# Decay sums of a gated recurrence: two levels in one product of 256 columns, and the order of three engines redrawn

### What does this kernel compute?

```python
def _gla_scan(q, k, v, log_a, s0):
    ...
    def step(s, inp):
        qc, kc, vc, ac = inp
        bcum = jnp.cumsum(ac, axis=2)
        o_inter = jnp.einsum('bhtd,bhde->bhte', qc * jnp.exp(bcum), s)
        diff = bcum[:, :, :, None, :] - bcum[:, :, None, :, :]
        decay = jnp.exp(jnp.where(mask[:, :, None], diff, -jnp.inf))
        att = jnp.einsum('bhtd,bhsd,bhtsd->bhts', qc, kc, decay)
        o_intra = jnp.einsum('bhts,bhse->bhte', att, vc)
        b_last = bcum[:, :, -1:, :]
        s_new = jnp.exp(b_last[:, :, 0, :])[..., None] * s + jnp.einsum('bhsd,bhse->bhde', kc * jnp.exp(b_last - bcum), vc)
        return s_new, o_inter + o_intra
    ...

def _gla_bidirectional(ctx_in, lat_in):
    ...
    o_cf, s_f = _gla_scan(qc, kc, vc, lfc, s0)
    o_cb, s_b = _gla_scan(_flip(qc), _flip(kc), _flip(vc), _flip(lbc), s0)
    o_lf, _ = _gla_scan(ql, kl, vl, lfl, s_f)
    o_lb, _ = _gla_scan(_flip(ql), _flip(kl), _flip(vl), _flip(lbl), s_b)
    return o_lf + _flip(o_lb), o_cf + _flip(o_cb)
```

### What was edited?

Levels 0 and 1, 2 and 3, 4 and 5 are taken as pairs. One product of 256 columns gives the sums of both levels of a pair for one direction and one token tile, and a PSUM bank (0 or 1 in turn) holds one token tile of both levels, instead of two token tiles of one level. Its output lies in parts of 64 contiguous columns; the reordering into token order moves to ScalarE's write, with one exponential of 256 columns for each level of a tile. P2 is laid out by level, token tile and query or key, and VectorE multiplies with all tiles of a level in one instruction for each of queries and keys, once the exponentials of all tiles of the pair are there. Level 6 stays as it was, in a function of its own. The table of sums is reordered on the host to suit. The order of the three engines is redrawn around the pairs, and the wait of the outer products for the former head's gains moves to the products with the states.

```diff
--- before.py
+++ after.py
@@ -323,7 +323,7 @@
         RA = SPARE[0:2 * RANK + 1, 0:TOK]
         P1 = at(12288, 4 * TOK, "p (k d n) -> p k d n", k=2, d=2)
         LOGS = P1[:, 0, :, :]
-        P2 = at(14336, 4 * TOK, "p (l b k n) -> p l b k n", l=2, b=2, k=2)
+        P2 = at(14336, 4 * TOK, "p (l t k n) -> p l t k n", l=2, t=TT, k=2)
         LASTE = at(14336, TOK)
         LAST = at(14336 + TOK, TOK)
         STATE = at(16384, 6 * GDV, "p (d s v) -> p d s v", d=2, s=3)
@@ -726,14 +726,23 @@
                         last = nc.scalar.activation(P1[:, 0, d, :], bank[4 + d][:, :], ACT.Copy)
                     last.then_inc(g_kready, 1)
 
-                def gla_level(i, n):
-                    if n >= 2:
-                        act.wait_ge(g_level, (layer * GH + i) * (1 + len(LEVELS)) + n)
-                    if n == len(LEVELS) - 1:
-                        exps(LASTE[:, 0:tq], bank[0][:, 0:tq])
-                    else:
-                        for b in range(nb):
-                            exps(P2[:, n % 2, b, :, :], two(b if nb == 2 else n % 2))
+                def gla_pair(i, p, *which):
+                    if p:
+                        act.wait_ge(g_level, (layer * GH + i) * (1 + len(LEVELS)) + 2 * p + 1)
+                    for t in which:
+                        if t >= nq:
+                            continue
+                        act.wait_ge(g_diff, T.next(g_diff))
+                        for l in range(2):
+                            dst, src = P2[:, l, t, :, :].rearrange("p k n -> p (k n)"), bank[t % 2][:, l * 2 * P:(l + 1) * 2 * P]
+                            half = LEVELS[2 * p + l]
+                            last = nc.scalar.activation(dst.rearrange("p (m e x) -> p m e x", e=2, x=half),
+                                                        src.rearrange("p (e m x) -> p m e x", e=2, x=half), ACT.Exp)
+                        last.then_inc(g_exp, 1)
+
+                def gla_last(i):
+                    act.wait_ge(g_level, (layer * GH + i) * (1 + len(LEVELS)) + len(LEVELS) - 1)
+                    exps(LASTE[:, 0:tq], bank[0][:, 0:tq])
 
                 pieces = [n for n, _ in quads].index(f"gh{layer}")
                 steps0 = T.now(gemm_step)
@@ -762,41 +771,37 @@
                 next_hi(0, 0)
                 taken(0, 1)
                 gla_tiles(0, 1, 2, 3)
+                gla_pair(0, 0, 0, 1)
                 gla_turned()
-                gla_level(0, 0)
                 taken(0, 2)
                 next_hi(0, 1, 2)
-                gla_level(0, 1)
+                gla_pair(0, 0, 2, 3)
                 for i in range(GH - 1):
                     taken(i, 3)
                     next_hi(i, 3)
-                    gla_level(i, 2)
                     gla_abs()
-                    gla_level(i, 3)
+                    gla_pair(i, 1, 0, 1, 2, 3)
                     gla_logs()
-                    gla_level(i, 4)
                     taken(i + 1, 0)
                     next_hi(i + 1, 0)
-                    gla_level(i, 5)
-                    gla_level(i, 6)
+                    gla_pair(i, 2, 0, 1, 2, 3)
+                    taken(i + 1, 1)
+                    gla_last(i)
                     gla_tiles(0, 1, 2, 3)
-                    taken(i + 1, 1)
+                    gla_pair(i + 1, 0, 0, 1)
                     gla_turned()
-                    gla_level(i + 1, 0)
-                    gla_level(i + 1, 1)
+                    gla_pair(i + 1, 0, 2, 3)
                     taken(i + 1, 2)
                     next_hi(i + 1, 1, 2)
...
@@ -1528,10 +1533,12 @@
                             last = V.scalar_tensor_tensor(o, e, 0.5, x, ALU.mult, ALU.mult)
                         last.then_inc(g_pair, 1)
                         return
-                    dve.wait_ge(g_exp, T.next(g_exp, nb))
-                    e = P2[:, n % 2, 0:nb, :, :]
-                    V.tensor_tensor(e[:, :, 0, :], e[:, :, 0, :], q.rearrange("p (b n) -> p b n", b=nb), ALU.mult)
-                    V.tensor_tensor(e[:, :, 1, :], e[:, :, 1, :], key.rearrange("p (b n) -> p b n", b=nb), ALU.mult).then_inc(g_pair, 1)
+                    if n % 2 == 0:
+                        dve.wait_ge(g_exp, T.next(g_exp, nq))
+                    for k, x in ((0, q), (1, key)):
+                        e = P2[:, n % 2, 0:nq, k, :]
+                        last = V.tensor_tensor(e, e, x.rearrange("p (t n) -> p t n", n=P), ALU.mult)
+                    last.then_inc(g_pair, 1)
 
                 def gla_place(m):
 
@@ -1592,30 +1599,33 @@
                 lo(1)
                 gla_decays(0)
                 gla_keys(0)
+                lo(2)
                 gla_level(0, 0)
-                lo(2)
                 gla_level(1, 0)
                 for i in range(GH - 1):
                     gla_states()
                     lo(1)
                     gla_place(0)
+                    gla_min()
                     gla_place(1)
-                    gla_min()
-                    for n in range(2, 5):
-                        gla_level(n, i)
-                        gla_place(n)
+                    gla_place(2)
+                    gla_level(2, i)
+                    gla_level(3, i)
+                    gla_place(3)
+                    gla_place(4)
                     gla_decays(i + 1)
+                    lo(1)
+                    gla_level(4, i)
                     gla_level(5, i)
                     gla_place(5)
-                    lo(1)
+                    gla_place(6)
                     gla_level(6, i)
-                    gla_place(6)
                     gla_place(7)
                     gla_keys(i + 1)
                     gla_squares()
                     gla_roots()
+                    gla_rows()
                     gla_level(0, i + 1)
-                    gla_rows()
                     gla_level(1, i + 1)
                     gla_gains(i)
                     lo(2)
...
@@ -2256,28 +2268,26 @@
                             last = gla_sums(i, o, d, b % 2 * 2 + j, columns)
                         last.then_inc(g_diff, 1)
 
-                def gla_level(i, n):
-                    half = LEVELS[n]
-                    if n == len(LEVELS) - 1:
-                        exps_done(i, 4 + (5 if nb == 2 else 4) * nb + 1)
-                        for t in range(nq):
-                            for d in range(2):
-                                o = bank[0][:, t * P + d * P // 2:t * P + (d + 1) * P // 2]
-                                last = gla_sums(i, o, d, t, TRI[:, TRI_LAST + d * P // 2:TRI_LAST + (d + 1) * P // 2])
+                def gla_pair(i, p, *which):
+                    for t in which:
+                        if t >= nq:
+                            continue
+                        exps_done(i, 4 + p * nq + t - 1)
+                        for d in range(2):
+                            at0 = TRI_LEVEL + (2 * p + d) * 2 * P
+                            columns = TRI[:, at0:at0 + 2 * P].rearrange("p (l k n) -> p l k n", l=2, k=2)
+                            whole, first, apart = bank[t % 2][:, :], P // 2 * (1 - d), P // 2 * (1 + 2 * d)
+                            o = bass.AP(whole.tensor, whole.offset + first, [list(whole.ap[0]), [2 * P, 2], [apart, 2], [1, P // 2]])
+                            last = gla_sums(i, o, d, t, columns)
                         last.then_inc(g_diff, 1)
-                        return
-                    for b in range(nb):
-                        exps_done(i, 4 + (n - 1) * 2 + b + 1 if nb == 2 else 3 + n)
-                        whole = bank[b if nb == 2 else n % 2][:, :]
-                        for j in range(2):
-                            for d in range(2):
-                                at0 = TRI_LEVEL + (2 * n + d) * P
-                                columns = TRI[:, at0:at0 + P].rearrange("p (k b x) -> p k b x", k=2, x=half)
-
-                                q0, k0 = j * P + (1 - d) * half, S + j * P + d * half
-                                o = bass.AP(whole.tensor, whole.offset + q0, [list(whole.ap[0]), [k0 - q0, 2], [2 * half, P // (2 * half)], [1, half]])
-                                last = gla_sums(i, o, d, 2 * b + j, columns)
-                        last.then_inc(g_diff, 1)
+
+                def gla_last(i):
+                    exps_done(i, 4 + 3 * nq - 1)
+                    for t in range(nq):
+                        for d in range(2):
+                            o = bank[0][:, t * P + d * P // 2:t * P + (d + 1) * P // 2]
+                            last = gla_sums(i, o, d, t, TRI[:, TRI_LAST + d * P // 2:TRI_LAST + (d + 1) * P // 2])
+                    last.then_inc(g_diff, 1)
 
                 def gla_scores(m, i):
                     if m == 0:
@@ -2288,13 +2298,13 @@
                         pe.wait_ge(g_att, (layer * GH + i) * (1 + len(LEVELS)) + m - 1)
                     n = m - 1
                     for t in range(nq):
```

(92 more changed lines are left out.)

### What did one profiled run look like?

The page is one execution under the profiler, slowest core; times in us unless marked ns, Lnnn a source line. Parts: engine busy times, 40 slices in busy tenths (PEclk is TensorE's granted clock), DMA queues, the critical chain, the costliest instruction groups (busy, mean ns, idle before and its releaser), DMA issues.

```text
span 2427.5 us, 34541 instructions
## 1 busy us (share of the span) xinstructions
PE 2301.8 (95%) x13618; PEld 2029.9 (84%) x13618; DVE 1514.7 (62%) x2774; ACT 971.3 (40%) x1533; POOL 34.1 (1%) x37
## 2 busy tenths in 40 slices
PE   7899999999999999999978999999989989889997
PEld 6788888789889899978866888888879889759997
DVE  6879996779995466554354534653465665456665
ACT  5564454565444434332223321222245434234343
POOL 0000000000000000000000000000001000000000
PEclk9899998999998999999978999999999999899999
DMA  5347864347763311123310333333222224305552
GB/s 182 93 158 240 263 204 147 114 132 245 256 213 128 96 44 36 36 71 96 83 31 0 96 96 96 97 96 103 79 79 63 62 63 155 96 9 174 173 183 105
DMA packets 177240, 284.65 MB, mean 117 GB/s; under 512 B 9460, under 2 KB 66932, under 8 KB 176824
## 3 DMA queue, kind: packets, MB, share of 16 engines
q1 hardware_dynamic: 174976, 276.60, 36.7%
q10 hardware_dynamic: 2104, 5.85, 0.7%
HBM read 281.37 MB, written 1.05 MB: 116 GB/s over the span
## 4 chain that ended last, share of the span: by engine, by line
PE 75%; DVE 13%; DVEq 4%; ACT 4%; issue 3%; DMA 1%; ACTq 0%; SPq 0%
PE bank L1858 20%; PE bank L1859 20%; PE bank L1860 20%; DVE WLO L920 3%; PE bank L2063 1%; PE bank L2480 1%; PE bank L2236 1%; PE bank L2235 1%; PE bank L2500 1%; PE bank L2298 1%; DVEq L1336 1%; DMA RAW<-in_e_w_in 1%; DVE ARENA L1333 1%; ACT WHI L464 1%; PE bank L2322 1%
## 5 line engine op out<-in xcount | busy, mean ns | idle before, releaser
L920 DVE TENSOR_TENSOR WLO<-RAW,WHI 128x1024 fp32r<-128x1024 f32 (+2 forms) x500 | 582.4, 1171 | 510.0 <-ACT WHI L464 497.1
L464 ACT ACTIVATE WHI<-RAW 128x1024 fp32r<-128x1024 f32 (+2 forms) x500 | 506.8, 1017 | 904.1 <-PE bank L1860 865.0
L1858 PE MATMUL bank<-ATH,WHI 128*128 128x256 f32 (+1 forms) x2032 | 660.8, 325 | 8.5 <-DVE ARENA L1473 2.1
L1859 PE MATMUL bank<-ATL,WHI 128*128 128x256 f32 (+1 forms) x2032 | 653.9, 322 | 0.0
L1860 PE MATMUL bank<-ATH,WLO 128*128 128x256 f32 (+1 forms) x2032 | 653.8, 322 | 0.0
L1858 PEld LDWEIGHTS bank<-ATH,WHI 128*128 128x128 f32 x2032 | 388.8, 191 | 41.7 <-DVE ARENA L1586 2.3
L1860 PEld LDWEIGHTS bank<-ATH,WLO 128*128 128x128 f32 x2032 | 388.7, 191 | 28.6
L1859 PEld LDWEIGHTS bank<-ATL,WHI 128*128 128x128 f32 x2032 | 388.9, 191 | 28.1
L1858 PE MATMUL bank<-WHI,ATH 128*128 128x512 f32 (+2 forms) x996 | 359.3, 361 | 10.7 <-DVE WLO L920 7.4
L1859 PE MATMUL bank<-WLO,ATH 128*128 128x512 f32 (+2 forms) x996 | 353.5, 355 | 0.0
L1860 PE MATMUL bank<-WHI,ATL 128*128 128x512 f32 (+2 forms) x996 | 353.2, 355 | 0.0
(11 more groups left out here) (284 smaller groups left out, 2567.9 us busy)
## 6 DMA issues: line engine op xcount, KB each, us to landing
RAW<-in_w_in SPq DMA_DIRECT2D x192, 512.0 KB, 3.6
RAW<-in_w_ff SPq DMA_DIRECT2D x128, 512.0 KB, 4.7
ARENA<-in_w_ada SPq DMA_DIRECT2D x64, 384.0 KB, 4.8
RAW<-in_o_w_in SPq DMA_DIRECT2D x24, 512.0 KB, 3.9
RAW<-in_e_w_in SPq DMA_DIRECT2D x16, 512.0 KB, 4.8
RAW<-in_w_ple_gate SPq DMA_DIRECT2D x16, 512.0 KB, 4.1
RAW<-in_w_br_gla SPq DMA_DIRECT2D x16, 512.0 KB, 3.6
RAW<-in_w_br_attn SPq DMA_DIRECT2D x16, 512.0 KB, 3.5
```

The source lines that it names most:

```text
L464: nc.scalar.activation(WHI[:, slot, 0:n], RAW[:, slot, 0:n], ACT.Copy).then_inc(hi_split, 1)
L920: V.tensor_tensor(WLO[:, slot, 0:n], RAW[:, slot, 0:n], WHI[:, slot, 0:n], ALU.subtract).then_inc(lo_split, 1)
L1858: mm(o, ah, bh, start=start, stop=False, skip_group_check=free)
L1859: mm(o, ah, bl, start=False, stop=False, skip_group_check=free)
```

### How long did it take before?

| | |
|---|---|
| time, median of 3 runs | 2431.46 us (2429.3 to 2434.36) |
| profiled execution, its time and its span | 2429.52 us, 2427.5 us |
| mean granted TensorE clock | 0.967 of full speed |
| TensorE matmul busy | 2301.8 us (95% of the span) |
| VectorE busy | 1514.7 us (62%) |
| ScalarE busy | 971.3 us (40%) |
| share of TensorE in the chain that ended last | 75% |

### What was predicted before the run?

TensorE was taken as the limit in layer 0; fewer matmuls bound the gain at 19 + 10 = 29 us. New waits left 16 + 5 = 21 us less, 2410 us; the strongest rival gave 2435 us, with no other range.

### What happened to the run time?

New time over old: 0.9862, so faster.

The kernel after takes 2398.27 us (median of 4 runs, 2394.75 to 2403.97), the kernel before 2430.38 us (median of 4 runs, 2426.82 to 2434.36). The ratio is 0.9862, with a 95% interval of 0.9845 to 0.9879: about 33.5 us less by the ratio (32.1 us by the medians), where 21 us were forecast.

What follows compares the result with a forecast made beforehand.

Steps and rivals of the forecast that it cites:

- the main term: Recurrence, TensorE: fewer, wider decay-sum matmuls save 4.8 us a head in layer 0 and 2.4 us in layer 1.
- the give-back: New waits in the recurrence: about 1 us a head in layer 0, and half of the gain lost in layer 1.
- the coarser chain: Sums, exponentials, VectorE's products, scores: VectorE starts a pair when all tiles are through; the next pair waits for earlier scores.
- ScalarE's cost: Exponentials of a pair: eight at 384 ns against four at 598 ns, 0.7 us more in layer 0, 0.3 us in layer 1.
- The feared way: Strongest rival, third pair: TensorE waits 5 us more a head in layer 0, 3 us in layer 1; 2435 us; no chance given.

### Why the time fell by more than predicted

**The direction and the main term were right.** Six of seven levels of decay sums went from 128 to 256 columns a matmul at half the count. The distance of two starts is 0.11 us at 128 columns and 0.12 us at 256, so 4.8 us a head of layer 0 and 2.4 us a head of layer 1 were forecast from the count. With matmuls of 128 columns put back, and all else of the kernel after kept, the kernel took 2427.63 us instead of 2398.27 us; a head at full clock was 4.8 us longer in layer 0 and 2.1 us longer in layer 1. This is the main cause: some 28 of the 33.5 us come from 288 sum matmuls fewer (13330 matmuls in the kernel after, 13618 before), on the engine that is busy 55.5 of the 56.1 us of a head of layer 0.

**The step that failed is the give-back.** The forecast took 1 us of new waits a head in layer 0 and half of the gain in layer 1, 8 to 9 us in all, because VectorE starts a pair only when all its tiles are through. (Its 3.9 us left a head in layer 0 should read 4.8 - 1 = 3.8 us, which moves the sum by less than 1 us.) Nothing was put in for what the redrawn order gains. Measured in heads at full clock, the waits went down in both: from 0.6 to 0.4 us a head in layer 0, and from 2.8 to 0.9 us a head in layer 1. With the sums alone put back to 128 columns, so that the matmul count is that of before and the order that of after, a head at full clock is still 0.3 us shorter than before in layer 0 and 1.7 us shorter in layer 1. That makes an estimate of 8 us over eight heads; by the ratio of the whole times it is 6 us (2 to 10 us). So where the forecast gave back 8 to 9 us, the rest of the change gained 6 to 8 us. A head fell from 56.11 to 51.01 us in layer 0 and from 41.31 to 37.53 us in layer 1.

**Why the coarser chain did not wait.** Its latency is real: VectorE's products of the third pair stand behind the decays of the next head. But a piece of the next head's value projection, 24 matmuls in 2.9 us, was moved ahead of the scores that need them. With that piece alone put back to where it stood before, TensorE waited 2.7 us a head in layer 0 and 2.9 us in layer 1, a slower clock followed each of these waits, and the kernel took 2423.32 us. The forecast did not count what this piece covers. In layer 1 the same move takes away the 1.8 us wait that the kernel before had for the products of a level, but it hardly pays alone. The old kernel with only that move took 2434.57 us, 1.0013 of before: a wait of 1.1 us a head came up at the turn (transposition) of the keys, which left 0.5 us a head gained in layer 1, and a head of layer 0 became 0.3 us longer. Which other parts of the new order give the rest of the 1.7 us was not taken apart.

**ScalarE's cost was mis-sized.** Eight exponentials of 256 columns against four of 512 were priced by their durations, 0.7 us more for a pair in layer 0, 2 us a head. They overlap: four of 256 columns in a row take 1.21 us, 0.30 us each, and ScalarE's busy time grew by 0.4 us a head. This price was one of the reasons for the give-back, and no term of the sum by itself.

**What was given back after all** lies in the last head of layer 0. There a projection piece stood between the scores of the last two levels; it now stands behind the values, and nothing covers the products of the last level (its place was not tried). Waits of TensorE there, in the kernel after, and three stretches of it (the length, busy time and count of TensorE's matmuls, its weight loads, VectorE, ScalarE and GpSimd, then the granted clock):

```profile
PE bank L2308 <- DVE ARENA L1533: 2.6, 1, 2.6
```

```profile
1020.00:1028.00 8.00, 5.74 (x42) 5.18 (x40) 5.45 (x11) 2.32 (x4) 0.00 (x0) 1.00 0.08 30
1028.00:1036.00 8.00, 6.85 (x21) 5.63 (x22) 1.95 (x5) 0.00 (x0) 0.00 (x0) 0.57 0.25 68
1036.00:1044.00 8.00, 8.00 (x37) 6.60 (x36) 6.39 (x25) 1.55 (x2) 0.00 (x0) 1.00 0.00 0
```

TensorE waits 2.6 us for the last level's products, and the granted clock falls to 0.57 behind it. In the kernel before TensorE waited nowhere longer than 0.8 us up to the values of that head, at a clock of 1.00.

**The feared way did not come.** The forecast's strongest rival was a slower kernel, with 5 us more of waits a head in layer 0 and 3 us in layer 1, behind two table loads and the decays. With the piece of projection in place the third pair's scores did not wait at all; without it they waited 2.7 us in layer 0 and 2.9 us in layer 1, about what the rival had put down for layer 1.

What stays open: the wait of the outer products for the former head's gains was moved as well. It wasn't tried alone. In the trace of after the gains end at 892.65 us and the outer products start at 892.73 us in one head, at 943.31 and 943.73 us in the next. So the wait, left in its old place, could have delayed them little if at all there, but what its move is worth was not measured. The lines of the first of the two, VectorE's gains and then TensorE's outer products (start, duration):

```profile
891.24 1.41 DVE L1593 TENSOR_SCALAR ARENA<-bank,COL 128x512 f32<-128x512 f32 x2
...
892.73 2.76 PE L2330 MATMUL bank<-ARENA 128*128 128x256 f32 x12
```

### What carries over to other kernels?

Price short matmuls by the distance of their starts: here 64, 128 and 256 columns cost 0.11, 0.11 and 0.12 us with a weight load each, so packing two narrow products with the same weights into one of 256 columns takes away nearly half of their time. When a change makes a dependent chain coarser, don't subtract a flat share for new waits: follow one handover through all engines' orders, and count what independent work stands between the producer and the consumer after the change. Look at the place that a moved piece leaves, too: here, moved alone, it took away one wait and uncovered another.

### What did the runs show of the hardware?

A wait of TensorE of 2.7 to 2.9 us cost more than its length. In the kernel with the value tile back in its late place there were six, and behind each the granted clock fell: the lowest stretch of 4 us behind each had a mean of 0.50 to 0.78, where 0.50 is the level of 1.2 GHz and the figures above it are stretches with both levels. That kernel lost 23 us where its new waits alone come to about 16 us (three heads of 2.3 us more and three of 2.9 us). The waits of 1.8 us of the kernel before in layer 1 had no such fall behind them: its clock there is 1.00 in all three heads. The Trainium skill ("TensorE: Matmul & The Clock Gate", section "Part 1: The HAM clock gate (the "warmup" mystery)") says that the gate sets the clock by how busy the engine has recently been; the falls behind waits agree. Not every fall has a wait ahead of it: in the kernel after with sums of 128 columns the clock was 0.97 in two heads of layer 0 whose waits were 0.4 us each. One of the two falls in stretches of 4 us, where TensorE is busy throughout before the clock falls and after:

```profile
897.00:901.00 4.00, 4.00 (x21) 3.44 (x20) 2.33 (x5) 1.54 (x2) 0.00 (x0) 1.00 0.11 39
901.00:905.00 4.00, 4.00 (x37) 3.93 (x36) 1.02 (x3) 0.00 (x0) 0.00 (x0) 1.00 0.51 131
905.00:909.00 4.00, 4.00 (x23) 3.88 (x22) 2.04 (x4) 1.19 (x2) 0.00 (x0) 0.58 0.02 6
```

This fall doesn't follow from the waits, and its cause stays open.
